# State-space convolution columns of groups 1 to 7 as seven block products, with the stage's other steps in a new order

## The edit

For groups 1 to 7 the two x columns of a group, and its B and C columns, become a unit each: a product of u (512 tokens by 1024 channels) with 1024 by 256 weights, made by seven block products of 256 tokens by 128 columns over 512 channels (28 matmuls 256 wide; before, 16 matmuls 512 wide). The row sums of u are made once and lie where h was, so x is loaded from DRAM a second time, after the combine stage's loads, for the residual. The column sums of each unit (four VectorE operations 512 wide) lie in the weights themselves, in sq and in new space; the sums behind (five VectorE operations 256 wide) write the columns to where ScalarE's copies wrote them. Group 0 stays as it was. On VectorE the four differences of the running sums and their min come ahead of xdt and xdec; on ScalarE the copies for the units come ahead of other work, and the table for Ln and Exp is loaded ahead of the wait for the sum of squares. The chunk products of the present group now lie between the block products of a unit.

The core of the diff (the functions are moved behind the helpers that they use; what was only moved is left out):

```diff
+        self.rows = K.big[0:32, at:at + 12 * T].rearrange("p (a b) -> p a b", b=T)
+        self.scan = self.CB.rearrange("p a b -> p (a b)")
+        differences = [K.h[:, 2 * i:2 * i + 2, :].rearrange("p a b -> p (a b)").rearrange("p (k t) -> p k t", t=HALF) for i in range(4)]
+        self.u_rows = Rows(K.u, differences)
+        self.T = (K.sq[0], K.sq[1], K.carve(T))
+        self.p1, self.p5 = K.rstd[:, 0:HALF], K.rstd[:, HALF:T]
+        self.Z = Seven(K, (0, 1, 2))
+        first, second = self.pre[0][:, 3:3 + T], self.pre[1][:, 3:3 + T]
+        self.c11, self.c21, self.c12, self.c22 = first[:, 0:HALF], first[:, HALF:T], second[:, 0:HALF], second[:, HALF:T]
+
+    def weights_of(self, n):
+
+        return self.w0 + 3 * (1 + n // 2) + n % 2
+
+    def unit(self, n):
+        w = self.weights_of(n)
+        if n % 2 == 0:
+            x = self.K.W.tile(w, KD, 256)
+            return Columns(x[:, :, 0:P], x[:, :, P:2 * P], self.T)
+        bc = two_tiles(self.K, w, KD, P)
+        return Columns(bc[:, 0], bc[:, 1], self.T)
+
+    def done(self, q, n):
+        return q.pe.at("w", self.weights_of(n))
+
...
+def unit_pe(K, X, q, n, between):
+    K.nc.tensor.wait_ge(*K.W.here(X.weights_of(n)))
+    seven_pe(K, q, n, X.u_rows, "u", X.unit(n), X.Z, (q.act, "c11", n), between).then_inc(*K.W.left(X.weights_of(n), q.pe))
+
+def z_pe(K, q, f, i, w0, b):
+    pe, w = K.nc.tensor, w0 + 3 * f + 2
+    wz = K.W.tile(w, KD, 256)
+    if i == 0:
+        pe.wait_ge(*K.W.here(w))
+    K.bank(b, q.act, "z", f, i)
+    for c in (2 * i, 2 * i + 1):
+        ins = products(pe, K.psum[:, b, c % 2 * 256:c % 2 * 256 + 256], [(tile(K.u[:, k, :], c), wz[:, k, :]) for k in range(KD)])
+    ins.then_inc(*(q.pe.tick("Z", f, 0) if i == 0 else K.W.left(w, q.pe)))
+
...
+def scores_state_pe(K, X, q, b):
+
+    pe, post = K.nc.tensor, X.post[b % 2]
+    pe.wait_ge(*q.act.at("silu", b, 2))
+    K.bank(6, q.act, "btok", b)
+    transposes(K, [(tile(K.psum[:, 6, :], c), tile(post[:, 2, :], c)) for c in range(NT)]) \
+        .then_inc(*q.pe.tick("tb", b))
+    pe.wait_ge(*q.act.at("silu", b, 3))
+    K.bank(7, q.dve, "CB", b)
+    for c in range(NT):
+        ins = pe.matmul(tile(K.psum[:, 7, :], c), tile(post[:, 2, :], c), tile(post[:, 3, :], c), start=True, stop=True)
+    ins.then_inc(*q.pe.tick("cb", b))
+
+def state_pe(K, X, q, b):
+    pe = K.nc.tensor
+    K.bank(6, q.dve, "prev", b, 2)
+    pe.wait_ge(*q.act.at("btok", b))
+    pe.wait_ge(*q.dve.at("xdec", b))
+    for c in range(3):
+        if c == 2:
+            K.bank(7, q.dve, "prev", b, 3)
+        pe.matmul(K.psum[:, 6 + c // 2, c % 2 * 256:c % 2 * 256 + 256], X.B_tok[:, c, :], X.xdec[:, c, :],
+                  start=True, stop=True).then_inc(*q.pe.tick("state", b, c))
+
+def y_parts_pe(K, X, q, b):
+
+    pe, post = K.nc.tensor, X.post[b % 2]
+    pe.wait_ge(*q.dve.at("prev", b, 3))
+    pe.wait_ge(*q.dve.at("W", b))
+    for i in range(2):
+        K.bank(4 + i, q.dve, "off", b, i)
+        K.bank(6 + i, q.dve, "yd", b, i)
+        for c in (2 * i, 2 * i + 1):
+            o = c % 2 * 256
+            pe.matmul(K.psum[:, 4 + i, o:o + 256], tile(post[:, 3, :], c), X.prev[:, c, :], start=True, stop=True)
+            for r in range(4):
+                ins = pe.matmul(K.psum[:, 6 + i, o + 64 * r:o + 64 * r + 64], X.W[:, r, c, :],
+                                X.xdt[:, c, 64 * r:64 * r + 64], start=True, stop=True)
+        ins.then_inc(*q.pe.tick("Y", b, i))
+
...
+def ssd_pe(K, X, q, it, w0, q_pool, w_pool):
+
+    b, f = it, it + 1
+    if b < 0:
+        for j in range(4):
+            pe_conv_column(K, X, q, f, j, w0)
+        for i in range(2):
+            z_pe(K, q, f, i, w0, 2 + i)
+        return
+
+    def scores_and_state(part_done):
+        if part_done == 2:
+            scores_state_pe(K, X, q, b)
+            state_pe(K, X, q, b)
+
+    def y_parts(part_done):
+        if part_done == 2:
+            y_parts_pe(K, X, q, b)
+
+    turn_x_pe(K, X, q, b)
+    if f < 8:
+        unit_pe(K, X, q, 2 * b, scores_and_state)
+        z_pe(K, q, f, 0, w0, 3)
+        unit_pe(K, X, q, 2 * b + 1, y_parts)
+        z_pe(K, q, f, 1, w0, 3)
+    else:
+        scores_and_state(2)
+        pool_project_pe(K, q_pool, 0, w_pool)
+        y_parts(2)
+        pool_project_pe(K, q_pool, 1, w_pool)
+    turn_y_of_group_pe(K, X, q, b)
+
...
+def c11_act(K, X, q, n):
+
+    act = K.nc.scalar
+    act.wait_ge(*q.pe.at("P2", n))
+    act.wait_ge(*(q.dve.at("conv", (n + 1) // 2, 2 - 2 * (n % 2))))
+    act.activation(X.c11, X.Z.r1, ACT.Copy).then_inc(*q.act.tick("c11", n))
+
...
+def ssd_act(K, X, q, qd, it, w0):
...
+    for i in range(2):
+        act.wait_ge(*q.pe.at("tx", b, i))
+        if i == 0 and b > 0:
+            act.wait_ge(*q.dve.at("skip", b - 1))
+        act.activation(merge(X.xs_tok[:, 2 * i:2 * i + 2, :]), K.psum[:, 4 + i, :], ACT.Copy) \
+            .then_inc(*q.act.tick("xtok", b, i))
+    if f < 8:
+        p1_act(K, X, q, 2 * b, X.Z)
+    act_silu(K, X, q, b, 2)
+    act_silu(K, X, q, b, 3)
+    if f < 8:
+        c11_act(K, X, q, 2 * b)
+    act.wait_ge(*q.pe.at("tb", b))
+    act.activation(merge(X.B_tok), K.psum[:, 6, :], ACT.Copy).then_inc(*q.act.tick("btok", b))
+    act.wait_ge(*q.dve.at("min", b))
+    Wf = X.W.rearrange("p r c l -> p (r c l)")
+    act.activation(Wf, Wf, ACT.Exp).then_inc(*q.act.tick("exp", b))
+    if f < 8:
+        p5_act(K, X, q, 2 * b, X.Z)
+        z_act(K, X, q, f, 0, w0, 3)
+        p1_act(K, X, q, 2 * b + 1, X.Z)
+        act_silu(K, X, q, f, 0)
+        act_silu(K, X, q, f, 1)
+        c11_act(K, X, q, 2 * b + 1)
+        p5_act(K, X, q, 2 * b + 1, X.Z)
+    ln_and_exp(K)
+    act.wait_ge(*q.dve.at("ss", b))
+    act.activation(X.nss, X.ss, ACT.Ln, scale=1.0 / 256, bias=K.eps[:, 0:1]).then_inc(*q.act.tick())
+    act.wait_ge(*q.act.now())
+    act.activation(X.nss, X.nss, ACT.Exp, scale=-0.5).then_inc(*q.act.tick("rstd", b))
+    if f < 8:
+        z_act(K, X, q, f, 1, w0, 3)
+    for j in range(2):
+        act.wait_ge(*q.pe.at("ty", b, j))
+        act.activation(X.y[:, 2 * b + j, :], K.psum[:, y_bank(b, j), :], ACT.Copy, scale=K.col("ssd_norm_g", 2 * b + j)) \
+            .then_inc(*q.act.tick("y", b, j))
+
...
+def unit_columns_dve(K, X, q, n):
+    dve = K.nc.vector
+    dve.wait_ge(*K.W.here(X.weights_of(n)))
+    if n:
+        dve.wait_ge(*X.done(q, n - 1))
+    columns_dve(K, q, n, X.unit(n))
+
+def unit_dve_sums(K, X, q, n):
+    K.nc.vector.wait_ge(*q.dve.now())
+    seven_dve(K, X, q, n, X.Z, X.done(q, n), X.c21, X.c22, X.c12)
+
+def ssd_dve(K, X, q, q_start, it):
+    dve, b, f = K.nc.vector, it, it + 1
+    if b < 0:
+        for j in range(4):
+            dve_conv(K, X, q, f, j)
+        dve.wait_ge(*q_start.act.at("u", KD - 1))
+        rows_dve(K, q, "u", X.u_rows)
+        unit_columns_dve(K, X, q, 0)
+        return
+    by_head = lambda a: X.hq(a, b).unsqueeze(3).to_broadcast([P, NT, 4, 64])
+    heads = lambda a: a.rearrange("p c (h d) -> p c h d", d=64)
+    h4 = lambda a: a.rearrange("p (h d) -> p h d", d=64)
+    merge = lambda a: a.rearrange("p a b -> p (a b)")
+    dve.wait_ge(*K.cs_in.at(b))
+    for r in range(4):
+        dve.tensor_tensor(X.W[:, r], X.cs_all[:, r, :].rearrange("p (c l) -> p c l", l=P),
+                          X.hq(1, b)[:, :, r].unsqueeze(2).to_broadcast([P, NT, P]), ALU.subtract) \
+            .then_inc(*(q.dve.tick("diff", b) if r == 3 else q.dve.tick()))
+    Wf = X.W.rearrange("p r c l -> p (r c l)")
+    dve.wait_ge(*q.dve.now())
+    dve.tensor_scalar(Wf, Wf, 0.0, None, ALU.min).then_inc(*q.dve.tick("min", b))
+    dve.wait_ge(*q.act.at("xtok", b, 1))
+    dve.tensor_tensor(heads(X.xdt), heads(X.xs_tok), by_head(0), ALU.mult).then_inc(*q.dve.tick("xdt", b))
+    dve.tensor_tensor(heads(X.xdec), heads(X.xs_tok), by_head(3), ALU.mult).then_inc(*q.dve.tick("xdec", b))
+    dve.wait_ge(*q.pe.at("cb", b))
+    dve.tensor_tensor(X.CB, K.psum[:, 7, :].rearrange("p (c l) -> p c l", l=P),
+                      K.c("upper").unsqueeze(1).to_broadcast([P, NT, P]), ALU.mult).then_inc(*q.dve.tick("CB", b))
+    dve.wait_ge(*q.act.at("exp", b))
+    dve.wait_ge(*q.dve.now())
+    for r in range(4):
+        dve.tensor_tensor(X.W[:, r], X.W[:, r], X.CB, ALU.mult) \
+            .then_inc(*(q.dve.tick("W", b) if r == 3 else q.dve.tick()))
+    dve.wait_ge(*q.pe.at("state", b, 1))
+    dve.tensor_copy(X.prev[:, 1, :], K.psum[:, 6, 0:256]).then_inc(*q.dve.tick())
+    for c in (1, 2):
+        dve.wait_ge(*q.dve.now())
+        dve.tensor_tensor(h4(X.prev[:, c + 1, :]), h4(X.prev[:, c, :]),
+                          X.cdb[:, c, 4 * b:4 * b + 4].unsqueeze(2).to_broadcast([P, 4, 64]), ALU.mult) \
+            .then_inc(*q.dve.tick())
+        dve.wait_ge(*q.dve.now())
+        dve.wait_ge(*q.pe.at("state", b, c))
+        dve.tensor_tensor(X.prev[:, c + 1, :], X.prev[:, c + 1, :], K.psum[:, 6 + c // 2, c % 2 * 256:c % 2 * 256 + 256],
```

(193 more changed lines are left out.)

219 lines of the change are left out of this document (46 added, 173 removed).

## What the kernel has to compute

```python
def ssd_chunked(xh, dt, A, Bm, Cm):            # chunks of Q = 128 tokens, G = 8 groups of R = 4 heads
    x = (xh * dt[..., None]).reshape(Bsz, nc, Q, G, R, P)
    ...
    a_cs = jnp.cumsum(a, axis=-1)
    L = segsum_exp(a)                           # exp of the differences of a_cs, lower triangle
    CB = jnp.einsum('bclgn,bcsgn->bcgls', Cc, Bc)
    y_diag = jnp.einsum('bcgls,bcgrls,bcsgrp->bclgrp', CB, L, x)
    decay_states = jnp.exp(a_cs[..., -1:] - a_cs)
    states = jnp.einsum('bclgn,bcgrl,bclgrp->bcgrpn', Bc, decay_states, x)
    ...
    y_off = jnp.einsum('bclgn,bcgrpn,bcgrl->bclgrp', Cc, prev, jnp.exp(a_cs))
    return (y_diag + y_off).reshape(Bsz, S, H, P)

def ssd_branch(z, xbc, dt_raw, conv_w, conv_b, dt_bias, A_log, D_skip, norm_g):
    xbc = jax.nn.silu(causal_dwconv(xbc, conv_w, conv_b))
    ...
    y = ssd_chunked(xs, dt, A, Bm, Cm) + D_skip[:, None] * xs
    y = y.reshape(Bsz, S, D_SSD) * jax.nn.silu(z)
    y = rmsnorm(y.reshape(Bsz, S, SSD_GROUPS, D_SSD // SSD_GROUPS), norm_g.reshape(SSD_GROUPS, -1))
    return y.reshape(Bsz, S, D_SSD)

def first_block(...):
    ...
    u = modulate(rmsnorm(h, norm_mix_g[l]), sh1, sc1)      # h = x here
    proj = u @ w_in[l]
    z, xbc, dt_raw, xp, gts = jnp.split(proj, SPLIT_OFFSETS, axis=-1)
    y_ssd = ssd_branch(z, xbc, dt_raw, ...) @ w_br_ssd[l]
    ...
    mixed = (g_ssd * y_ssd + g_pool * y_pool) @ w_out[l]
    h = h + g1[:, None, :] * mixed                         # x is read again here
    ...
```

## The kernel as it stood

| | before |
|---|---|
| time, median of 3 runs | 2689.45 us (2687.37 to 2691.23) |
| the profiled execution | 2683.02 us, span 2681.7 us |
| TensorE matmul busy | 2552.0 us, 95% of the span |
| VectorE busy | 1251.2 us, 47% |
| ScalarE busy | 674.9 us, 25% |
| mean granted clock of TensorE | 0.986 |

### Its profile

How to read it: one execution, slowest core, us unless ns; L and a number is a source line. 1 busy time by engine, 2 the same in 40 slices (tenths; PEclk the granted TensorE clock), 3 DMA queues, 4 the chain that set the end, 5 groups by cost and what they waited for, 6 DMA issues and landing times. The chain is left out here.

```text
span 2681.7 us, 43936 instructions
## 1 busy us (share of the span) xinstructions
PE 2552.0 (95%) x17844; PEld 1694.1 (63%) x17844; DVE 1251.2 (47%) x2624; ACT 674.9 (25%) x1172; POOL 166.1 (6%) x128
## 2 busy tenths in 40 slices
PE   8999999999999899899898979999999999999997
PEld 3666666588875667566575637756888554555544
DVE  4656655667643222122222138524777345444425
ACT  2333333101112111111111111133454223333322
POOL 0000000000000022222222200000000000000000
PEclk9999999999999899999999999999999999999999
DMA  6222202335332689999899962341010422111120
GB/s 274 110 84 89 79 32 84 120 126 204 142 122 99 278 329 368 391 335 392 314 393 376 346 226 87 134 173 61 27 51 31 158 79 73 58 53 48 63 75 32
DMA packets 83735, 436.64 MB, mean 163 GB/s; under 512 B 16432, under 2 KB 16944, under 8 KB 39888
## 3 DMA queue, kind: packets, MB, share of 16 engines
q1 hardware_dynamic: 54592, 372.92, 35.4%
q0 software_dynamic: 18096, 37.80, 5.5%
q10 hardware_dynamic: 10848, 23.10, 2.3%
HBM read 400.65 MB, written 61.41 MB: 172 GB/s over the span
## 5 line engine op out<-in xcount | busy, mean ns | idle before, releaser
L284 PE MATMUL psum_all<-u,weights 128*128 128x512 f32 x704 | 306.9, 593 | 0.0
L284 PEld LDWEIGHTS psum_all<-u,weights 128*128 128x128 f32 x704 | 132.4, 190 | 157.7 <-issue 157.3
L1898 PE MATMUL psum_all<-big 128*32 128x256 f32 (+2 forms) x1648 | 195.9, 387 | 8.7 <-DMA big<-t_experts 7.3
L1898 PE MATMUL psum_all<-weights,big 128*64 128x256 f32 (+2 forms) x1296 | 189.3, 398 | 6.1 <-DMA weights<-t_experts 5.7
L964 PE MATMUL psum_all<-big,weights 128*128 128x256 f32 x832 | 191.4, 381 | 2.1 <-ACT sq L1021 1.3
L964 PEld LDWEIGHTS psum_all<-big,weights 128*128 128x128 f32 x832 | 156.9, 190 | 29.1 <-issue 5.1
L1898 PEld LDWEIGHTS psum_all<-big 128*32 128x32 f32 (+2 forms) x1648 | 137.9, 133 | 42.1 <-issue 11.9
L1898 PEld LDWEIGHTS psum_all<-weights,big 128*64 128x64 f32 (+2 forms) x1296 | 131.5, 148 | 48.0 <-issue 14.6
L964 PE MATMUL psum_all<-big 128*128 128x256 f32 x688 | 156.3, 379 | 0.0
L1933 DVE COPY big<-psum_all 128x256 f32<-128x256 f32 x46 | 19.5, 425 | 281.3 <-PE psum_all L294 274.6
L964 PEld LDWEIGHTS psum_all<-big 128*128 128x128 f32 x688 | 130.5, 190 | 19.9 <-DVE big L2617 0.8
(11 more groups left out here) (459 smaller groups left out, 3989.2 us busy)
## 6 DMA issues: line engine op xcount, KB each, us to landing
big<-t_experts SPq DMA_DIRECT2D x96, 1024.0 KB
weights<-t_experts SPq DMA_DIRECT2D x96, 1024.0 KB
weights<-t_ada SPq DMA_DIRECT2D x24, 1024.0 KB, 7.1
weights<-t_rkvg SPq DMA_DIRECT2D x16, 1024.0 KB, 8.6
rwkv_inputs<-big ACTq DMA_DIRECT2D x48, 256.0 KB, 2.3
big<-rwkv_inputs SPq DMA_DIRECT2D x8, 1280.0 KB, 7.1
weights<-t_x SPq DMA_DIRECT2D x8, 1024.0 KB, 5.1
weights<-t_BC SPq DMA_DIRECT2D x8, 1024.0 KB, 5.2
```

The lines of the kernel that those rows point to most:

```text
L284: last = pe.matmul(out, lhsT, rhs, start=n == 0, stop=n == len(terms) - 1)
L1898: ins = pe.matmul(K.psum[rows, bank, n * F_E:(n + 1) * F_E], xT[:, k, rows], X.part(r, n, KD, F_E)[:, k, :], start=k == 0, stop=k == KD - 1)
```

## Forecast, written ahead of the run

The prediction took order to bind: state products wait for xdec, which VectorE reaches late, making the loop 51.5 us against 50.3. Six loops cost 7 us, the start 13, the last loop gives back 4: +16, 2705 us, range 2693 to 2717.

## Timing with the edit

Slower: a run takes 0.74% more time than it did.

| | before | changed |
|---|---|---|
| median | 2690.34 us (4 runs, 2687.37 to 2704.2) | 2713.66 us (4 runs, 2707.72 to 2721.9) |
| ratio to before | 1 | 1.0074, 95% interval 1.0051 to 1.0097 |
| the profiled execution | 2683.02 us, span 2681.7 us | 2721.90 us, span 2720.6 us |
| TensorE matmul busy | 2552.0 us, 95% | 2561.6 us, 94% |
| VectorE busy | 1251.2 us, 47% | 1317.6 us, 48% |

The change made the kernel slower by 0.74%, about 20 us.

The account below looks back on a forecast made before the run.

Parts of the forecast that it names:

- the path of 25.8 us to xdec: VectorE, end of Y products to xdec: tail 8.0, sums 2.2, y 1.2, columns 2.5, convolutions 5.8, decay steps 2.5 + 1.2, xdt/xdec 2.4.
- first Y products: Start of the state-space stage: the first Y comes 13 us later, behind row differences and a column set on VectorE.
- six loops from one Y end to the next: State-space stage: each loop 51.5 us with handoffs against 50.3, so six such loops cost 7 us.
- last loop: End of the state-space stage: the last, shorter loop gives back 4 us.
- TensorE's work falls by some 3.4 us a group, to 47.0: State-space stage: each two-column unit needs 28 half-width products instead of the worth of 32; TensorE alone would need 47.0 us.
- TensorE stalls some 4 us at each state: State-space stage: each group's state products wait for xdec, stalling TensorE for some 4 us.
- TensorE goes from the state products to the end of the Y products in 25.5 us: TensorE's part of each loop, from state to the end of Y: 1.3 + 6.9 + 6.9 + 5.2 + 5.2 us.
- Four sums of u's rows push a copy on VectorE: At the start, four 2048-element row differences, about 2.3 us each, delay the copy of headq and the load of the sums.
- The second load of x is hidden: Loading x from DRAM again for the residual should be hidden, adding no time.
- +16 us, 2705: Whole kernel: net 16 us slower, 2705 us; chances 0.80 slower, 0.10 within 0.2%, 0.10 faster.
- The strongest way to the other side: VectorE's tail some 4 us shorter than summed: TensorE binds again at 47 us a group, about 2672 us; 0.10 for faster.

## Looking back

### Why the prediction was right, and which terms were off

The main cause, as measured: on VectorE the four decay differences and the min stand ahead of xdt, xdec and CB, behind a chain that the block products' sums and column differences lengthened. TensorE's state products read xdec, and the step CB (the masked scores) frees the PSUM bank that they write. TensorE waits at the state products 3.5 us in a usual group, 29.4 us in all, and works at half its clock for a stretch behind each wait. With those three steps moved back ahead, and all block products kept, the kernel took 2672.81 us, 0.9933 of the kernel before (0.9902 to 0.9964), while the changed kernel took 2713.66, 1.0074 (1.0051 to 1.0097).

The sum for the stage, by the start of the combine stage behind it (528.1 us before, 552.7 after), in three terms that the runs separate:

| term | from, to | us |
|---|---|---|
| block products without the waits | 528.1 before, 509.5 with the three steps moved ahead | -18.6 |
| the waits at full clock | 509.5, 536.3 with the waits filled by useless products | +26.8 |
| the half clock behind the waits | 536.3, 552.7 in the changed kernel | +16.4 |
| all | | +24.6 |

The useless products are about as long as the wait that they fill (3.6 against 3.5 us), which makes the split between the second and the third term a fair one, from one trace of each kernel.

The forecast named the main cause and its size, the path of 25.8 us to xdec. Its total was reached by terms that missed in both directions, so that it came as near as it did is partly luck. By the ends of the Y products (118.9, 424.7 and 471.2 us for the first, seventh and last group before; 129.3, 449.7 and 495.9 after):

| term of the forecast | forecast, us | measured, us |
|---|---|---|
| first Y products | +13 | +10.4 |
| six loops from one Y end to the next | +7 | +14.6 |
| last loop | -4 | -0.4 |
| all | +16 | +24.6 |

Point by point:

- *TensorE's work falls by some 3.4 us a group, to 47.0.* Right, as a mean over seven loops: with the waits gone a group took 47.0 us, against 50.3 before. The gain exists, and the order of steps on another engine spent it.
- *VectorE reaches xdec 25.8 us behind the Y products.* Right in mechanism and size: 25.4 us, from 129.5 to 154.9 us, without one wait of VectorE in between.
- *TensorE stalls some 4 us at each state.* Right: 3.5 us in most groups, 4.5 at most.
- *TensorE goes from the state products to the end of the Y products in 25.5 us, so the loop is 51.5 against 50.3, and six loops cost 7 us.* Right at full clock: with the waits filled by useless products the six loops took (436.1 - 127.8) / 6 = 51.4 us each. But they took (449.7 - 129.3) / 6 = 53.4 us, and the term was too small in two ways. It held TensorE to its full clock, as all rows of the kernel before showed it (1.00 in every window of the stage). Behind each of the eight waits the granted clock fell, to 0.50 or close to it in some stretch: in the second group the state products took 2.90 us and the next eight records 3.43, where 1.46 and 1.89 were the full-clock times. Filling the wait with products that nothing reads gave 16.4 us back over the stage, 12.2 of them in these six loops, so this is what the waits cost beside their own length. The Trainium skill ("TensorE: Matmul & The Clock Gate", Part 1) describes a gate that lets an idle array run at 1.2 GHz and restores 2.4 GHz with sustained work; the 0.50 and 1.00 in these rows agree. And the 50.3 is a mean that holds the short last loop; the first six took (424.7 - 118.9) / 6 = 51.0 us.
- *Four sums of u's rows push a copy on VectorE, and the load of the running sums behind it, so the first Y products come 13 us later.* Near in size, wrong in mechanism. They came 10.4 us later (129.3 against 118.9 us). The four sums are 1024 elements a partition and took 1.22 us each; the prediction, and the description of the change above it, had them at 2048 elements, some 2.3 us. They pushed nothing: the copy started 0.4 us later (89.13 against 88.70 us), and the decay differences, which wait for the loaded sums, started no later, as VectorE's timeline shows before and after:

```profile
95.98 2.50 DVE L837 TENSOR_TENSOR big<-big 128x512 f32<-128x512 f32 x4 [1.63 <-DMA big<-ssd_sums]
```

```profile
95.83 2.50 DVE L1093 TENSOR_TENSOR big<-big 128x512 f32<-128x512 f32 x4 [6.00 <-DMA big<-ssd_sums]
```

What came later is xdec, which now stands behind these steps, so the state products started at 102.0 us in place of 98.6, 3.4 later. From there to the end of the Y products TensorE's new order holds 25.6 us of work at full clock, in place of 20.3, and the half clock added 1.7: 3.4 + 5.3 + 1.7 = 10.4.
- *The last, shorter loop gives 4 us back.* Wrong. It took 46.2 us, but in the kernel before the last loop is short too, 46.6, so it gave back 0.4.
- *The second load of x is hidden.* Right: VectorE's residual steps waited for TensorE alone, 36.3 us against 36.4 before.
- *+16 us, 2705.* The stage grew by 24.6 us, the kernel by 0.74%, 20 us; the forecast lacked the clock, had a wrong reason for the later start, and counted the loops against a mean that held the short one. 2713.66 us lies inside the range of 2693 to 2717, nearer its upper end than the forecast had it.
- *The strongest way to the other side, 2672 us with VectorE's tail some 4 us shorter.* The number was met, but a shorter way to xdec was not enough: with xdt and xdec alone moved ahead of the advanced steps, 3.7 us, the kernel took 2699.11 us, and with CB moved too 2672.81.

That the order alone is not the cause is shown too: in the kernel before, with the decay steps ahead but no block products, the combine stage started only 3.65 us later: 2.0 from the first group, and 1.7 from a slow clock in the last. In the groups between VectorE had up to 8.7 us of idle time, waiting for the turned x, and the steps fit in. That kernel's whole time was 0.32% longer (0.10 to 0.54%), more at the median than those 3.65 us; where the rest lies stays open.

### What to carry to other kernels

When work moves from a busy engine to one with spare time, follow the second engine's queue from the event that releases it to the step that the first engine needs next: 32 busy us of 50 left room for the sums, but not ahead of xdec. After such a change reorder the receiving engine's queue so that steps which feed, or free a bank for, the bounding engine come first, and look for all of them: with xdt and xdec moved and CB left behind, the third state product still waited 3.0 us. A recurring wait of TensorE is charged at more than its length when the granted clock falls behind it: here 26.8 us of waiting brought another 16.4. And when a loop is forecast against a period before, leave the odd first and last loops out of both: 50.3 us was a mean, and the usual loop took 51.0.

### What the runs showed of the hardware

A wait of 3.46 us, behind 44 us in which TensorE had been busy at clock 1.00 (107 to 151 us), was followed by a granted clock of 0.50 to 0.52 for about 6 us of work (155.1 to 161.0 us). In other groups the slow stretch was shorter: at 263.75 us, at 0.50, the state products took 2.90 us, and the records behind them, at 0.94, already 2.01 in place of 3.43.

Waits of one length did not always have one outcome. In the kernel with xdt and xdec alone moved, a wait of 3.01 us at the state products was followed by full clock at 304.5 us (the next eight records took 1.89 us) and by 0.50 at 355.6 us (3.62 us); of its eight waits three were followed by a slow stretch. The wait of 2.23 us in the last group was followed by clock 1.00 in the kernel before, and by 0.78 and 0.75 in that kernel with VectorE's order alone changed.

And 3.6 us of products that nobody reads, placed in each wait, shortened the stage by 16.4 us and left the clock at 1.00; the whole kernel took 2702.42 against 2713.66 us at the median, with intervals that overlap (1.0028 to 1.0081 and 1.0051 to 1.0097 of the kernel before).
